# A hybrid decoder step: the normalisation and the turned mixing rows put later in the attention slot

## The edit

`yn` moves on VectorE from before the last head's scores to behind `rr(1)`, ahead of the reciprocal of the denominators (`rden`). `mixT` moves on TensorE from before `sq(1)` to behind `rr(2)`; the cache transposes `b.both(0)` and then `off1` follow it. ScalarE's copy moves behind its copy `R` and ahead of the cache copies. The wait for that copy moves from `sq(1)` to `off1`, and `mixT` waits for VectorE's copy of `sq2` instead of `sq0`. The first and the last slot keep their order.

```diff
-PE_A = ("2gramD 2gram23 2sq0 2gram4 2rr0 1mixT 2sq1 2rr1 2sq2 2rr2 2off1 2off2 2mv 2off3 2wt "
+PE_A = ("2gramD 2gram23 2sq0 2gram4 2rr0 2sq1 2rr1 2sq2 2rr2 1mixT 2off1 2off2 2mv 2off3 2wt "
-ACT_A = "2sq0 1mixT 2sq1 2sq2 2off1".split()
+ACT_A = "2sq0 2sq1 2sq2 1mixT 2off1".split()
-DVE_A = "1hnx 2gramD 2gram23 2sq0 2gram4 2rr0 1yn 2sq1 2rr1 2sq2 2rr2 2off1".split()
+DVE_A = "1hnx 2gramD 2gram23 2sq0 2gram4 2rr0 2sq1 2rr1 1yn 2sq2 2rr2 2off1".split()
@@ TensorE, sq
-                    if r == 1 and self.seam:
-                        pe.wait_ge(act_a.sem, act_a.at(("a", self.l, self.i - 1), "mixT"))
@@ TensorE, off1
                     pe.wait_ge(dve_a.sem, dve_a.at(self.k, f"rr{ROUNDS - 1}"))
+                    if self.seam:
+                        pe.wait_ge(act_a.sem, act_a.at(("a", self.l, self.i - 1), "mixT"))
@@ TensorE, mixT
-                        pe.wait_ge(dve_a.sem, dve_a.at(("a", self.l, self.i + 1), "sq0"))
+                        pe.wait_ge(dve_a.sem, dve_a.at(("a", self.l, self.i + 1), "sq2"))
@@ TensorE, slot
                 t.s(7)
-                w.mixT()
                 x.sq(1)
...
                 x.rr(2)
+                w.mixT()
                 end_of_slot(x, y, b)
@@ VectorE, slot
                 x.rr(0)
-                w.yn()
                 t.s(7)
                 x.sq(1)
                 x.rr(1)
+                w.yn()
                 t.rden()
                 x.sq(2)
```

## The program it belongs to

```python
def step(s, inp):
    r_t, w_t, k_t, v_t, kk_t, a_t = inp
    sa = jnp.einsum('bhvk,bhk->bhv', s, -kk_t)
    s = (s * w_t[:, :, None, :] + sa[..., None] * (kk_t * a_t)[:, :, None, :]
         + v_t[..., None] * k_t[:, :, None, :])
    return s, jnp.einsum('bhvk,bhk->bhv', s, r_t)
...
m = jnp.mean(y, -1, keepdims=True)
var = jnp.mean(jnp.square(y - m), -1, keepdims=True)
yn = ((y - m) * lax.rsqrt(var + GN_EPS)).reshape(b_, t_, RWKV_DIM) * lnx_g + lnx_b
bonus = (jnp.sum(r * k * r_k, -1, keepdims=True) * v).reshape(b_, t_, RWKV_DIM)
out = (yn + bonus) * g
...
h = LN(alpha*h + concat(A,B,C) @ w_out)
h = LN(alpha*h + HierMoE(h))
```

## Where the time went without the edit

| | |
|---|---|
| median of three runs | 3193.65 us |
| the profiled execution | 3192.24 us, span 3190.0 us |
| TensorE matmul busy | 2771.0 us (87%) |
| VectorE busy | 1426.2 us (45%) |
| ScalarE busy | 790.1 us (25%) |
| GpSimd busy | 653.8 us (20%) |
| share of TensorE in the chain that ended last | 75% |
| share of VectorE in the chain that ended last | 11% |
| mean granted TensorE clock | 0.926 |

### One profiled run, no edit

How to read it: one execution, slowest core, us unless ns; L and a number is a source line. 1 busy time by engine, 2 the same in 40 slices (tenths; PEclk the granted TensorE clock), 3 DMA queues, 4 the chain that set the end, 5 groups by cost and what they waited for, 6 DMA issues and landing times.

```text
span 3190.0 us, 56735 instructions
## 1 busy us (share of the span) xinstructions
PE 2771.0 (87%) x22522; PEld 1551.8 (49%) x22522; DVE 1426.2 (45%) x3976; ACT 790.1 (25%) x1875; POOL 653.8 (20%) x651
## 2 busy tenths in 40 slices
PE   6998889989979959999399978999998899699980
PEld 3545566666655533333145456666666455233320
DVE  4112667666643462222451056666655335422227
ACT  0101354444431101111100024444444220011110
POOL 1000111111100025555310011111111000455534
PEclk9998899999989979999699969999999899799995
DMA  7113232322232439998731132333222225499956
GB/s 277 65 37 98 67 115 90 90 90 89 90 102 92 187 132 329 363 360 295 277 143 52 39 106 74 119 90 100 86 82 87 106 87 220 162 364 364 362 194 228
DMA packets 171844, 503.08 MB, mean 158 GB/s; under 512 B 48413, under 2 KB 89377, under 8 KB 146369
## 3 DMA queue, kind: packets, MB, share of 16 engines
q1 hardware_dynamic: 101760, 307.91, 28.3%
q0 software_dynamic: 50240, 120.23, 10.9%
q10 hardware_dynamic: 19584, 71.31, 5.7%
HBM read 629.93 MB, written 86.89 MB: 225 GB/s over the span
## 4 chain that ended last, share of the span: by engine, by line
PE 75%; DVE 11%; ACT 3%; DMA 3%; issue 3%; DVEq 3%; another core or an unknown queue 3%; POOL 0%; ACTq 0%; SPq 0%
PE ps L820 68%; PE ps L817 7%; DMA c_x<-xd 2%; DVE grams L2191 1%; DVE S_all L2655 1%; DVE uu L2191 1%; ACT PT L1663 1%; DVE c_x L2227 1%; DVEq L2656 1%; DMA c_b<-ybd,dga 1%; ACT kT L1663 0%; ACT S_all L1919 0%; DVE negm L2657 0%; DVE c_h L2205 0%
## 5 line engine op out<-in xcount | busy, mean ns | idle before, releaser
L820 PE MATMUL ps<-w_slots,xbT 128*64 128x512 f32 (+1 forms) x2048 | 462.2, 604 | 18.6 <-DVE xbT L3131 18.6
L820 PE MATMUL ps<-hT,w_in 128*128 128x512 f32 x896 | 390.6, 597 | 3.5 <-ACT hT L1663 3.5
L747 POOL DMA_INDIRECT xb<-xd,idall x256 | 256.9, 1004 | 153.0 <-issue 81.0
L820 PEld LDWEIGHTS ps<-w_slots,xbT 128*64 128x64 f32 x2048 | 144.9, 139 | 290.4 <-issue 271.4
L820 PE MATMUL ps<-w_out,o_mixT 128*128 128x512 f32 x576 | 261.9, 602 | 20.0 <-issue 18.7
L820 PEld LDWEIGHTS ps<-hT,w_in 128*128 128x128 f32 x896 | 171.0, 192 | 216.4 <-issue 211.0
L820 PE MATMUL ps<-w_slots,hidT 128*64 128x512 f32 (+1 forms) x1024 | 231.9, 593 | 3.8 <-issue 2.5
L820 PE MATMUL ps<-grams 64*64 64x64 f32 (+1 forms) x4624 | 187.1, 232 | 51.4 <-DVE grams L2191 21.9
L3131 DVE STREAM_TRANSPOSE xbT<-xb 128x1024 f32<-128x1024 f32 x64 | 79.7, 1245 | 337.7 <-DMA xb<-xd,idall 337.6
L820 PEld LDWEIGHTS ps<-grams 64*64 64x64 f32 (+1 forms) x4624 | 166.0, 145 | 81.6 <-issue 25.0
L820 PEld LDWEIGHTS ps<-w_out,o_mixT 128*128 128x128 f32 x576 | 107.4, 193 | 139.7 <-issue 137.9
(11 more groups left out here) (395 smaller groups left out, 4300.8 us busy)
## 6 DMA issues: line engine op xcount, KB each, us to landing
w_slots<-in_w_gu SPq DMA_DIRECT2D x64, 2048.0 KB
w_slots<-in_w_dn SPq DMA_DIRECT2D x64, 1024.0 KB
ybd<-yb ACTq DMA_DIRECT2D x64, 512.0 KB
pd<-stage SPq DMA_DIRECT2D x56, 256.0 KB, 2.6
out_y<-c_h ACTq DMA_DIRECT2D x27, 512.0 KB, 2.9
w_in<-in_w_in SPq DMA_DIRECT2D x6, 2048.0 KB, 25.6
o_mixT<-mixd SPq DMA_DIRECT2D x18, 512.0 KB, 4.5
o_h<-out_y SPq DMA_DIRECT2D x18, 512.0 KB, 4.9
```

What stands on the lines that cost most here:

```text
L747: pool.indirect_dma_start(xb[p % 2][:, 256 * q:256 * q + 256], None, x_quarters, bass.IndirectOffsetOnAxis(ap=idall[:, NE * q + p:NE * q + ...
L820: return pe.matmul(out, lhsT, rhs, start=start, stop=stop, skip_group_check=True)
```

## Timing with the edit

New time over old: 1.0192, so slower.

The changed kernel takes 3255.11 us (3251.52 to 3260.65) against 3194.53 us before: ratio 1.0192, 95% interval 1.0172 to 1.0211. It is 61 us slower, where 49 us less had been forecast.

A forecast was written before the change was run, and what follows sets the result against it. The prediction took the kernel to be bound by TensorE's in-order queue, with gaps waiting for the attention tile before; 42 + 20 - 13 = 49 us off gave 3145 us, 8 in 10 between 3117 and 3172.

The forecast's parts named there:

- the late turn is free: Before the off-diagonal products: the turned rows come where the cache transposes cover their copy; no cost set for it.
- a way to a slower kernel: Whole slot: rounds chained through VectorE, 1.97 us longer per slot, copy uncovered before off-diagonal products; about 3221 us, slower 0.04.
- The two waits: Slot's middle: TensorE's waits for the normalisation and the turned rows' copy vanish, 3.0 us a slot, 42 us over fourteen.
- The clock: Products right behind the gap: shorter idle time keeps TensorE's granted clock up, up to 32 us back, 20 taken.
- The reciprocal behind the normalisation and clock loss that only moves: Short slots: TensorE waits for VectorE's delayed reciprocal, some 10 us; part of the clock loss only moves; 13 us against.

## Looking back

### Why the prediction was wrong

**Main cause.** The kernel became slower because ScalarE's copy of the turned rows also releases a store in SyncE's in-order queue, and behind that store stand the loads of the next tile. With the copy later, the next tile's features (`xs`) are loaded when ScalarE already needs them. ScalarE waits for them some 8 us a slot (98.5 us over 13 waits), and TensorE waits for the cache copies behind that (97.3 us over 12). With the store put behind those loads and nothing else altered, the changed kernel took 3123.7 us instead of 3255.1. With that store alone made late in the kernel before, the time was 3326.6 us instead of 3200.2.

**The step that failed.** The prediction held that the late turn is free, since "the copy is covered by the cache transposes". On TensorE that is so: the off-diagonal products start without a wait for the copy. But the copy has a second consumer, the store, and only TensorE's, VectorE's and ScalarE's queues were followed; the cost of the loads behind that store was put at nothing, and it measured 125 us. The prediction also named a way to a slower kernel: a longer chain through VectorE and an uncovered copy in front of the off-diagonal products. It had the sign of the outcome, but for a reason that did not occur. The stretch in question, the middle of a slot from the first half of the normalisation to the copy of the first off-diagonal product, became shorter in all 14 full slots, and in none of them did TensorE wait for the copy of the turned rows.

**The two waits, 42 us: right.** The prediction took 42 us for TensorE's waits for the normalisation and for the copy of the turned rows. In the 14 full slots of the kernel before they are 42.4 us, and in those of the changed kernel they are gone. Over the 14 middles TensorE's idle time fell from 72 to 29 us.

**The clock, 20 us taken of at most 32: somewhat too small.** The 14 middles, 386.1 us before, are 316.5 after. Of these 70 us, 43 are the idle time and 26 are the same work at the higher of the two clocks, 2.4 GHz: the products of a middle took 16.79 us instead of 18.82 in an early slot, and 26.25 instead of 28.96 in a late one. The Trainium skill, "TensorE: Matmul & The Clock Gate", Part 1, says that the array's clock is halved when the engine has been less busy; this trace agrees: the granted clock of the early slot's middle rose from 0.86 to 1.00 when two idle gaps, 2.05 and 0.78 us, left it.

**The reciprocal behind the normalisation and clock loss that only moves, 13 us against: too large.** TensorE waits for the reciprocal 4.6 us in six slots, and every one of the 14 middles runs at a granted clock of 1.00, so there no clock loss was moved. The later place on VectorE even gains: with the store behind the loads, the changed kernel took 3123.7 us, and 3135.5 with the normalisation alone put back.

**The sum.** What had been forecast at 49 us was in truth 72: 3123.7 us for the change against 3195.5 for the kernel before, both with the store behind the loads. In the kernel before, that move of the store by itself brought nothing (ratio 0.9989, interval 0.9975 to 1.0004). What was missing is the loss of 125 us. It lies in the twelve ends of slots (from the copy of the first off-diagonal product to the next slot's normalisation) in which a further tile is begun, 10.4 us each: 97 us of idle time, and 28 of products that ran slower behind the stall.

**What of the queue costs.** It is not the load of `xs` alone. With `xs` put ahead of the store, and the cache stores, the rows and the rotary table left behind it, the kernel took 3188.3 us: ScalarE then waited 3.6 us a slot for the rows and the table. The rows load into the buffer that the cache stores read, so they are issued only when those have landed. In layer 0 of the changed kernel SyncE waited 17.8 us in six slots for that; in one slot the last store was issued at 508.76 and the load of the rows at 511.61. The Trainium skill, "DMA: Bandwidth & Descriptors", Anatomy of one DMA, puts a fixed cost of about 2 us on a transfer of the GpSimd path, most of it the receipt of the write. The transfers here are issued from SyncE; the smallest of the loads, 32 KB for the rotary table, took a median of 2.1 us from issue to landing in the changed kernel, which agrees in size.

### What to carry to other kernels

Before an instruction is moved, list everything that waits for it, the DMA queues' waits too: a store that nobody reads soon can hold up loads behind it that somebody needs soon. In an in-order DMA queue put the transfers in the order in which their waits are met, not in the order in which the program speaks of them; here that one reordering turned the change from 1.9% slower into 2.5% faster. And read the kernel before for slack in its loads: in a slot of layer 0 `xs` was issued 9.6 us ahead of its use, and it took 5 to 9 us to land in the changed kernel, so a lead of 11 us less could not be free. Part of that lead goes because the change works: the work ahead of the load's user became 4.4 us shorter, so its data was needed that much sooner.

### What the runs showed of the hardware that was not expected

A stall costs more than its length: in one end, 7.6 us more idle time cost 11.3, since the products in it ran at a granted clock of 0.88 instead of 1.00, and over the twelve ends 97 us of idle time cost 125. The load of `xs` (512 KB) took 5.1 to 8.8 us from issue to landing (median 5.7) in the changed kernel, against a median of 2.2 for the rows (176 KB). And the stretch that the stall had lengthened came back to the hundredth of a microsecond (45.93 us) once its load was early.
